# The third matrix of each later expert is asked for by ScalarE's queue instead of SyncE's

### Which function is being tuned?

```python
D_MODEL, SEQ, DEPTH, N_EXPERTS, EXPERT_HIDDEN = 1024, 256, 2, 32, 512

def expert_block(args):
    xb, e = args
    return (jax.nn.silu(xb @ w1[e]) * (xb @ w3[e])) @ w2[e]

y_disp = lax.map(expert_block, (x_disp.reshape(n_blocks, DISPATCH_ROWS, d), block_expert))
y = y_disp.reshape(-1, d)[dest] * gate_sorted[:, None].astype(x.dtype)
return jax.ops.segment_sum(y, tok_sorted, num_segments=n_tok).reshape(b, s, d)
```

### What was edited?

The third matrix of experts 4 to 31 is no longer issued by SyncE. ScalarE issues it, on its own DMA queue, after it has copied the last result of the expert whose slot is taken over. SyncE still issues the first two matrices of these experts, and all twelve loads of experts 0 to 3. The loop of ScalarE over the experts is unrolled by four to name the slots; the helper `expert_weights` moves up unchanged.

```diff
                 def next_expert(e, j, last=False):
 
                     m, first = load_units(sp, L, e)
-                    for m_ in range(3):
+                    for m_ in range(2):
                         s = slots[j][m_]
                         sp.wait_ge(used_up[m_], first + m)
...
                 a.wait_ge(units_ready, L + 1)
-                with a.Fori(0, NE) as e:
+                def expert_rows(e):
+
                     m, first = load_units(a, L, e)
                     with a.Fori(0, ROUNDS // 2) as ra:
...
+                    return m, first
+
+                def next_results(e, j, m, first, last=False):
+
+                    s = moe_slots[L][j][2]
+                    a.wait_ge(fam.y_done, first + m)
+                    src = expert_weights(PARTS[2], L, e + SETS)
+                    if last and j == SETS - 1:
+                        a.dma_start(slot_ap(s)[:, 0:MOST], src[:, 0:MOST]).then_inc(loaded[s], 16)
+                        a.dma_start(slot_ap(s)[:, MOST:4096], src[:, MOST:4096]).then_inc(rest_in[2], 16)
+                        return
+                    if j == SETS - 1:
+                        a.sem_inc(rest_in[2], 16)
+                    a.dma_start(slot_ap(s), src).then_inc(loaded[s], 16)
+
+                with a.Fori(0, TURNS - 2) as i:
+                    for j in range(SETS):
+                        next_results(i * SETS + j, j, *expert_rows(i * SETS + j))
+                for j in range(SETS):
+                    e = (TURNS - 2) * SETS + j
+                    next_results(e, j, *expert_rows(e), True)
+                for j in range(SETS):
+                    expert_rows((TURNS - 1) * SETS + j)
                 moe_norm_act(a, 3 * L + 2)
```

More of the change, by code:

```diff
@@ L335, in load_units, with expert_weights @@
             return m, first
+        PARTS = ("moe_w1", "moe_w3", "moe_w2")
+        def expert_weights(name, L, e):
+            at_ = bass.ds(e, 1) if not isinstance(e, int) else slice(e, e + 1)
+            return T[name][L][at_].rearrange("o (p k) n -> p (o k n)", p=P)
         block = ctx.enter_context(nc.Block())
@@ L401, in _ @@
             load_cols("mv1", T["mem_wv"], 512)
[L403 to L408, removed]
             for L in range(DEPTH):
```

### What does the profiler show before the change?

The page is one execution under the profiler, slowest core; times in us unless marked ns, Lnnn a source line. Parts: engine busy times, 40 slices in busy tenths (PEclk is TensorE's granted clock), DMA queues, the critical chain, the costliest instruction groups (busy, mean ns, idle before and its releaser), DMA issues.

```text
span 1381.6 us, 33102 instructions
## 1 busy us (share of the span) xinstructions
PE 1145.1 (83%) x11896; PEld 731.1 (53%) x11897; DVE 393.6 (28%) x1030; ACT 168.8 (12%) x470; POOL 28.5 (2%) x83
## 2 busy tenths in 40 slices
PE   8999999987997677668699999999897767757756
PEld 7885558554553344335358867655454433434333
DVE  1972632342231221112132133253222111211213
ACT  1212502110110000001020001111110000000001
POOL 3000000000000000000000000000000000000000
PEclk9999999998998988889899999999999887888888
DMA  9756058499999999999996657465999999999996
GB/s 347 250 183 244 9 189 342 186 352 426 429 427 430 427 429 428 428 429 428 429 406 251 243 197 319 182 236 207 426 427 430 427 430 427 428 429 428 428 428 258
DMA packets 68378, 477.40 MB, mean 346 GB/s; under 512 B 8364, under 2 KB 13772, under 8 KB 43500
## 3 DMA queue, kind: packets, MB, share of 16 engines
q1 hardware_dynamic: 66284, 470.27, 83.0%
q0 software_dynamic: 2048, 6.47, 1.4%
HBM read 473.58 MB, written 3.15 MB: 345 GB/s over the span
## 4 chain that ended last, share of the span: by engine, by line
PE 56%; DMA 31%; SPq 5%; issue 4%; DVE 2%; another core or an unknown queue 1%; ACT 1%; ACTq 1%; POOL 0%; DVEq 0%
DMA slot<-in_moe_w_dram 20%; PE bank L566 12%; PE bank L1044 12%; DMA ring<-in_moe_w_dram 10%; PE bank L589 8%; SPq L477 5%; PE bank L1062 4%; PE bank L1070 3%; PE bank L1028 2%; PE bank L574 2%; PE bank L775 2%; PE bank L929 1%; PE bank L947 1%; PE bank L623 1%; PE bank L515 1%
## 5 line engine op out<-in xcount | busy, mean ns | idle before, releaser
L1044 PE MATMUL bank<-ring,xT 128*32 128x256 f32 x1920 | 177.7, 452 | 43.3 <-DMA ring<-in_moe_w_dram 43.3
L1044 PE MATMUL bank<-slot,xT 128*32 128x256 f32 x1120 | 163.7, 457 | 2.2 <-issue 2.2
L566 PE MATMUL bank<-xT,ring 128*128 128x256 f32 x656 | 143.3, 379 | 0.7 <-PE bank L566 0.7
L1044 PE MATMUL bank<-held,xT 128*32 128x256 f32 x608 | 89.1, 458 | 56.6 <-DMA slot<-in_moe_w_dram 46.4
L1044 PEld LDWEIGHTS bank<-ring,xT 128*32 128x32 f32 x1920 | 91.3, 129 | 84.1 <-issue 64.5
L566 PEld LDWEIGHTS bank<-xT,ring 128*128 128x128 f32 x656 | 124.1, 190 | 17.7 <-issue 1.1
L1589 DVE SCALAR_TENSOR_TENSOR xT<-xT,bank 64x256 f32<-64x256 f32 x73 | 30.3, 415 | 348.7 <-ACT xT L1855 348.6
L1044 PE MATMUL bank<-spare,xT 128*32 128x256 f32 x512 | 78.7, 475 | 45.6 <-DMA ring<-in_moe_w_dram 43.2
L589 PE MATMUL bank<-ring,slot 128*128 128x512 f32 x256 | 111.4, 593 | 0.8 <-PE bank L566 0.8
L1062 PE MATMUL bank<-ring,xT 128*32 128x256 f32 x1824 | 109.6, 381 | 1.9 <-DVE xT L1599 1.5
L1044 PE MATMUL bank<-gains,xT 128*32 128x256 f32 x512 | 74.5, 455 | 36.1 <-DMA slot<-in_moe_w_dram 36.1
(11 more groups left out here) (290 smaller groups left out, 1110.1 us busy)
## 6 DMA issues: line engine op xcount, KB each, us to landing
ring<-in_moe_w_dram SPq DMA_DIRECT2D x94, 2048.0 KB, 46.4
slot<-in_moe_w_dram SPq DMA_DIRECT2D x46, 2048.0 KB, 48.3
held<-in_moe_w_dram SPq DMA_DIRECT2D x16, 2048.0 KB, 39.2
spare<-in_moe_w_dram SPq DMA_DIRECT2D x16, 2048.0 KB, 46.9
gains<-in_moe_w_dram SPq DMA_DIRECT2D x16, 2048.0 KB, 47.0
ring<-in_od_w_in_dram SPq DMA_DIRECT2D x6, 2048.0 KB, 21.2
ring<-in_xa_wq_dram SPq DMA_DIRECT2D x4, 2048.0 KB, 11.5
ring<-in_xa_wo_dram SPq DMA_DIRECT2D x4, 2048.0 KB, 12.5
```

Of the source, the lines that this page charges most:

```text
L566: ins = mm(ps, w[:, k, c0:c0 + P], rhs[:, k, :], start=(k == 4), stop=(k == 3))
L1044: ins = mm(b1[qs[2 * m + h], 0:S], xg[:, k, :], ws[m][:, k, h, :, :], start=(k == 0), stop=(k == KC - 1))
```

### How fast was the old version?

| what | value |
|---|---|
| median of 3 runs | 1385.27 us (1383.77 to 1385.79) |
| profiled execution, its own time | 1383.4 us |
| its span | 1381.6 us |
| granted clock of TensorE, mean | 0.929 |
| PE busy | 1145.1 us (83%) |
| DVE busy / ACT busy | 393.6 us (28%) / 168.8 us (12%) |
| chain that ended last: PE / DMA / SPq | 56% / 31% / 5% |
| DMA queue of SyncE (hardware) | 470.27 MB, 83.0% of 16 engines' span |

### What happened to the run time?

The edit cost 1.7% of the run time.

The kernel with the change takes 1408.18 us (median of 4 runs, 1407.22 to 1409.03), against 1384.66 us for the kernel before (4 runs, 1383.77 to 1385.79). The ratio is 1.0173, with a 95% interval of 1.0159 to 1.0187: slower by 23.5 us. The profiled execution after took 1409.03 us, with a span of 1407.2 us; the two profiled executions differ by 25.6 us, 2 us more than the medians.

A forecast was written before the change was run, and what follows sets the result against it. The prediction took weight transfers to bound the kernel where the change acts. 1385.3 us plus 9.8 (last layer) and 6 (layer 0) gave 1401, cut slightly for uneven sharing to 1400 us, range 1386 to 1409.

The forecast's parts named there:

- order of arrival: Expert stages: no byte is removed and the stream ends as before; thirds land early and wait, first and second matrices fall behind.
- Engines serving the two queues by turns: DMA engines in the expert stages were expected to alternate between SyncE's and ScalarE's queues, so third matrices overtake.
- landing 10 us after issue: On ScalarE's queue a third matrix was to land about 10 us after its issue instead of 47.
- The last layer, where two thirds would overtake the second matrix of expert 30, for 9.8 us: Last layer's end: expert 30's second matrix lands two matrices later, on PE's path, costing the whole 9.8 us.
- Layer 0, 6 us: End of layer 0's experts: expert 30's second matrix comes near 702, its hidden products began at 696.09; about 6 us later.
- ScalarE's issue costs little: ScalarE in the expert loop: SyncE's shortest issue is 0.33 us, and the next tanh is 3.5 us away.
- The next layer carries layer 0's loss on: After layer 0: the next layer is bound by PE, so layer 0's loss of about 6 us stays.
- The rival of a freed SyncE: ScalarE's queue frees SyncE from 3.7 us issues, closing stream gaps with arrival order hardly moved: 1380 us; chance of faster 0.09.

### Why was the prediction right in kind, and where it fell short?

The prediction was 1400 us within 1386 to 1409; the kernel took 1408.18 us. It forecast 15 us of loss, and 23.5 us were measured. The parts below come from one profiled execution of each kernel; these two differ by 25.6 us.

**The main cause, which was forecast: order of arrival.** The expert stages are bound by a stream of weights at 428 GB/s, which the change does not speed up. SyncE's queue holds a backlog of five to eight matrices, mostly seven; a third matrix (w2, needed last of an expert's three; a third for short) that is asked for on ScalarE's empty queue overtakes it, lands 14 us after its issue instead of 49 (medians over experts 8 to 27), and waits in its slot. The first and second matrices, for which PE stops, come later in turn: the last one it stops for landed 14.7 us nearer to the stream's end in layer 0 (expert 29's) and 8.7 us nearer in the last layer (expert 30's). At the end of a layer hardly anything of that is made up (2.4 and 1.4 us in the two layers), since what PE still has to do is counted from the last such stop. With only the third matrices of the last four experts of each layer moved, the kernel took 1406.55 us, 22 of the 24 us; with only those four put back to SyncE it took 1385.97 us; with them asked for two experts later on ScalarE's queue, 1393.72 us.

**Engines serving the two queues by turns: right; landing 10 us after issue: short.** While a third matrix was under way in the kernel after, the packet records give 223 GB/s to ScalarE's queue and 206 GB/s to SyncE's (summed over the 9 us ahead of the last 2 us before each landing of experts 10 to 27), although SyncE had far more outstanding. The Trainium skill, page "DMA: Bandwidth & Descriptors", section "Queues, rings and completion order", states that each DMA engine goes round robin between the queue rows that have work, packet by packet. The trace agrees as to the shares: nearly equal, one matrix against a backlog of about seven. The prediction put the landing 10 us after the issue, and 14 us were measured: the packets of a third take 9.8 us, as it had them, but 3.4 us pass ahead of the first and 0.9 us behind the last (medians over experts 8 to 27). So a third is under way nearly all the time an expert takes (14.7 us).

**The last layer, where two thirds would overtake the second matrix of expert 30, for 9.8 us: nearly right.** The second matrix of expert 30 lands with two matrices behind it instead of four, 10.9 instead of 19.7 us ahead of the stream's end, so 8.7 us. The stream itself was 1.3 us longer and PE made up 1.4 us behind the stop. That stage grew from 422.5 to 431.1 us, by 8.6.

**Layer 0, 6 us: the step that was mis-sized; it measured 16.3 us.** I took the second matrix of expert 30 as what would hold PE, and compared its new landing with the 696.09 at which expert 30's hidden products began. Its landing was put at 702 and came at 707.2, the shift of the stream included. But the stop that counted was that of expert 29, whose tokens make two units (before, the second began at 688.3, ahead of the landing for expert 30 at 692.4), and it is three matrices that now land ahead of its second one, not two: 19.7 us ahead of the stream's end instead of 34.4, or 14.7 us. The row that shows it had been read (the landing at 677.76 with four units behind it); what was left out is that this stop moves too. The measured stage grew from 417.1 to 433.3 us, by 16.3: about 14.7 for the order, 3.9 for a longer stream, which the prediction let end where it ended before, less 2.4 that PE made up. The kernel before and the kernel after, in the unit behind that stop:

```profile
678.00:684.00 6.00, 6.00 (x64) 3.10 (x63) 0.00 (x0) 0.00 (x0) 0.00 (x0) 0.54 1.01 429
```

```profile
697.00:701.00 4.00, 3.47 (x64) 2.39 (x64) 0.00 (x0) 0.00 (x0) 0.00 (x0) 1.00 1.02 434
```

After, PE started the unit at the full granted clock (1.00, which is 2.4 GHz) and took 3.66 us for the 64 products; before, it was granted 0.54 on the mean, which is mostly the lower level of 1.2 GHz, and took 6.39. The idle wait ahead of the unit was shorter after, 3.6 against 4.5 us. This is the clock's part as the two traces show it; it was not tested by itself.

**ScalarE's issue costs little: right for the tanh, wrong for the request.** One issue takes 0.35 us, and the waits from the end of the hidden products to the tanh that follows sum to 18.8 us over 73 units, before 18.2. But ScalarE asks 2.4 us behind the third-matrix products, and at the start of layer 0's stage that costs stream time: the third later load was asked for 15.2 us behind the first instead of 11.5, the stream fell to 85 GB/s over 5 us instead of 308, or 2.6 us at 428 GB/s, and the whole stream of the layer lasted 421.5 us instead of 417.6. With the thirds of both the first four and the last four later experts (4 to 7 and 28 to 31) back with SyncE the kernel took 1382.54 us, 3.4 us less than with those of the last four alone back. The stream of layer 0 was shorter by 2.7 us of that; the remaining 0.7 us stay open.

**The next layer carries layer 0's loss on: right.** 17.2 us were missing at the end of layer 0's experts, and 17.1 us at the first later load of the last layer.

**The rival of a freed SyncE: fell.** It held that SyncE's shorter issues would close gaps in the stream, for 1380 us. The issues of later loads did get short, from a median of 2.7 to 0.34 us over all of SyncE's; those into the ring slots, of the kernel after (durations min/median/max in ns):

```profile
L477 SPq DMA_DIRECT2D ring<-in_moe_w_dram x40: 327/342/908, 312.4 to 1311.6; - x40
```

The stream ran at the same rate, 429 GB/s before and 428 after. The Trainium skill, page "DMA: Bandwidth & Descriptors", section "Issuing engines are not separate DMA queues", says that issuing from several engines saves only the sequencer's time to issue. The trace agrees: the issues got short and the rate stayed.

### What carries over to other kernels?

When transfers are the bound and a queue has a backlog, a second queue is a way to overtake and not a way to go faster: ask, for each buffer, how much of the stream is still to come behind it when the compute engine stops for it, because that number sets the end. Work out the tail for every stop near the end, not for the last one alone, since a unit with more work behind it can be the one that holds the end. Keep transfers on one queue in the order of need. Asking later on the second queue helps in part: two experts later gave back 14.5 of the 24 us here. And see who asks first where the stream starts thin, since a request that came 3 to 4 us later there went with a stream that was longer by as much (421.3 and 421.5 us against 417.6).

### What did the runs show of the hardware?

- A queue with one transfer of 2048 KB got 223 GB/s beside one with a backlog of five to eight that got 206: sharing goes by queue, not by how much is outstanding.
- A transfer of 2048 KB on the nearly empty queue landed 14 us after its issue: 3.4 us to the first packet, 9.8 us of packets at half of the stream's rate, and 0.9 us behind the last.
- SyncE's issues last a median of 2.7 us with nine to eleven transfers of its own under way and 0.34 us once one matrix in three goes through another queue; neither figure moved the stream's rate.
- Moving the third matrices of the middle 20 experts of each layer to the second queue left the time within 0.3% of before (0.9978 to 0.9997), so an overtaking that the rest of the stream can absorb is free.
